# A two-layer decoder trunk: the 64-wide products of its recurrent branch dealt over more quarters of the TensorE array

**Trace summary.** The page is one execution under the profiler, slowest core; times in us unless marked ns, Lnnn a source line. Parts: engine busy times, 40 slices in busy tenths (PEclk is TensorE's granted clock), DMA queues, the critical chain, the costliest instruction groups (busy, mean ns, idle before and its releaser), DMA issues.

```text
span 761.6 us, 13286 instructions
## 1 busy us (share of the span) xinstructions
PE 730.1 (96%) x5194; PEld 631.2 (83%) x5194; DVE 474.2 (62%) x711; ACT 340.4 (45%) x569; POOL 86.8 (11%) x46
## 2 busy tenths in 40 slices
PE   5999989999999999999889998999999999999994
PEld 4999878988889889788669987899888998897883
DVE  3757967856553543776776679487465544347766
ACT  4477333456344423545334653434644433354450
POOL 4004301001000000310310132010000000005000
PEclk9999999999999999999989999999999999999998
DMA  8564432463233333446625452434433324234651
GB/s 279 181 186 121 131 111 67 149 161 110 83 93 103 94 101 113 136 146 233 192 85 179 150 167 83 139 112 118 121 109 92 92 68 139 83 113 137 219 168 56
DMA packets 66385, 99.43 MB, mean 131 GB/s; under 512 B 16826, under 2 KB 21396, under 8 KB 66324
## 3 DMA queue, kind: packets, MB, share of 16 engines
q1 hardware_dynamic: 66324, 98.59, 42.9%
HBM read 96.74 MB, written 1.84 MB: 129 GB/s over the span
## 4 chain that ended last, share of the span: by engine, by line
PE 87%; DVE 8%; ACT 1%; DMA 1%; issue 1%; POOL 0%; SPq 0%; POOLq 0%; DVEq 0%; ACTq 0%
PE pb L710 15%; PE pb L712 14%; PE pb L711 14%; PE pb L701 6%; PE pb L703 6%; PE pb L702 6%; PE wb L640 5%; PE wb L585 4%; PE wb L606 3%; DVE w_lo L934 2%; PE wb L620 2%; PE wb L596 1%; PE wb L657 1%; PE wb L650 1%; PE wb L544 1%; DVE xres L1179 1%
## 5 line engine op out<-in xcount | busy, mean ns | idle before, releaser
L934 DVE TENSOR_TENSOR w_lo<-raw,w_hi 128x1024 fp32r<-128x1024 f32 x168 | 216.9, 1306 | 105.7 <-ACT w_hi L768 104.4
L768 ACT ACTIVATE w_hi<-raw 128x1024 fp32r<-128x1024 f32 x168 | 174.7, 1046 | 166.0 <-PE pb L712 112.9
L710 PE MATMUL pb<-w_hi,xt_hi 128*128 128x512 f32 (+1 forms) x416 | 168.8, 406 | 3.8 <-POOL w_lo L1272 2.9
L712 PE MATMUL pb<-w_hi,xt_lo 128*128 128x512 f32 (+1 forms) x416 | 161.7, 389 | 0.0
L711 PE MATMUL pb<-w_lo,xt_hi 128*128 128x512 f32 (+1 forms) x416 | 161.5, 388 | 0.0
L701 PE MATMUL pb<-xt_hi,w_hi 128*128 128x256 f32 x400 | 117.2, 293 | 0.0
L703 PE MATMUL pb<-xt_hi,w_lo 128*128 128x256 f32 x400 | 114.5, 286 | 0.0
L702 PE MATMUL pb<-xt_lo,w_hi 128*128 128x256 f32 x400 | 114.5, 286 | 0.0
L710 PEld LDWEIGHTS pb<-w_hi,xt_hi 128*128 128x128 f32 x416 | 80.2, 193 | 22.4 <-ACT xt_hi L778 4.4
L712 PEld LDWEIGHTS pb<-w_hi,xt_lo 128*128 128x128 f32 x416 | 79.9, 192 | 16.6
L711 PEld LDWEIGHTS pb<-w_lo,xt_hi 128*128 128x128 f32 x416 | 80.4, 193 | 13.9
(11 more groups left out here) (213 smaller groups left out, 989.5 us busy)
## 6 DMA issues: line engine op xcount, KB each, us to landing
raw<-in_w_in SPq DMA_DIRECT2D x132, 512.0 KB, 3.8
raw<-in_w_out SPq DMA_DIRECT2D x16, 512.0 KB, 4.5
raw<-in_w_branch_a SPq DMA_DIRECT2D x8, 512.0 KB, 3.5
raw<-in_w_branch_c SPq DMA_DIRECT2D x8, 512.0 KB, 3.5
raw<-in_w_branch_b SPq DMA_DIRECT2D x8, 512.0 KB, 4.7
xres<-in_x SPq DMA_DIRECT2D x2, 512.0 KB, 4.9
raw<-in_w_in SPq DMA_DIRECT2D x4, 256.0 KB, 3.9
gate<-in_ln_g SPq DMA_DIRECT2D x2, 512.0 KB, 5.3
```

What stands on the lines that cost most here:

```text
L710: mm(o, ah, hi[:, cs], start=(first and kk == 0), stop=False)
L712: last = mm(o, al, hi[:, cs], start=False, stop=(final and kk == kn - 1))
L768: return A(w_hi[:, slot(n)], raw[:, rslot(n)], ACT.Copy).then_inc(act_done, 1)
L934: return tt(w_lo[:, slot(n)], raw[:, rslot(n)], w_hi[:, slot(n)].bitcast(f32), ALU.subtract).then_inc(dve_done, 1)
```

**Starting point.**

| what | value |
|---|---|
| time, median of 3 runs | 763.04 us (760.86 to 763.62) |
| span of the profiled execution | 761.6 us |
| PE busy | 730.1 us, 96% |
| DVE busy | 474.2 us, 62% |
| ACT busy | 340.4 us, 45% |
| POOL busy | 86.8 us, 11% |
| DMA | 99.43 MB, mean 131 GB/s |

**Task.**

```python
h = x @ w_in                                   # 1024 -> 8576 columns
oa = moba_attention(rope(qa), rope(ka), va)    # 8 heads, causal (256 tokens are one block)
ob = rwkv7_time_mix(rb, kb, vb, wlo, alo, ...)
oc = swa_sink_attention(rope(qc), rope(kc), vc, sinks)
merged = sum(sigmoid(g_i) * ((o_i * silu(z_i)) @ w_branch_i))
x = layer_norm(ALPHA * x + merged @ w_out)
```

```python
decay = exp(-DECAY_SCALE * sigmoid(w0 + tanh(w_lo) @ w_up))   # low-rank products
a     = sigmoid(a0 + a_lo @ a_up)
state = state * w_t + (state @ -kk_t) (kk_t * a_t) + v_t k_t  # 64 x 64 per head
y_t   = state @ r_t
```

**Modification.**

`WORK` loses ten of its twenty inverse fills a layer: `w1`, `t1`, `tt1`, `w2`, `tt2` exist now once for each t, and a fill holds the 16 products of both chunk parities in turn, written into the two partition halves of one bank, copied or added by one instruction of ACT or DVE over 128 partitions. `tt1` of a t is issued right behind `t1`. The waits between them name the step of the same t in place of the last one. `dec` and `icl` of one index, and the two head parities of one `rs`, are issued as pairs: one routine first waits for two banks, then takes turns between the array's row halves (and, in `rs`, its column halves), and each bank keeps its own count of completion. The gaps move: the `rs` pairs stand in gaps 25, 26, 28 and 29, where before four fills stood in gap 28.

```diff
@@ -98,16 +98,15 @@
...
-WORK += [(11, "dec", i) for i in range(2)] + [(11, "icl", i) for i in range(2)]
+WORK += [(11, kind, i) for i in range(2) for kind in ("dec", "icl")]
...
-WORK += [(24 + i // 2, "rs", i // 4, (i % 4) // 2, i % 2) for i in range(8)]
+WORK += [(24 + i // 2, "rs", i // 4, i % 2, (i % 4) // 2) for i in range(8)]
...
-for _i, (_c, _t) in enumerate([(c, t) for c in range(2) for t in range(2)]):
-    WORK += [(38 + _i // 2, "w1", _c, _t), (41 + _i // 2, "t1", _c, _t), (42 + _i // 2, "tt1", _c, _t),
-             (44 + _i // 2, "w2", _c, _t), (47 + _i // 2, "tt2", _c, _t)]
+for _t in range(2):
+    WORK += [(38 + _t, "w1", _t), (41 + _t, "t1", _t), (41 + _t, "tt1", _t), (44 + _t, "w2", _t), (47 + _t, "tt2", _t)]
...
 for _c in range(NC):
...
@@ -119,23 +118,23 @@
...
-    ("pv", "C", 1): 1, ("pv", "C", 5): 0.5, ("rs", 0, 0, 0): 1, ("rs", 0, 0, 1): 1, ("rs", 0, 1, 0): 1.5,
-    ("rs", 0, 1, 1): 1.5, ("rs", 1, 0, 0): 2.5, ("rs", 1, 0, 1): 2.5, ("rs", 1, 1, 0): 1.5, ("rs", 1, 1, 1): 1.5,
-    ("sc", "A", 4): 0.5, ("sc", "C", 2): 1, ("t1", 0, 1): 0.5, ("tt1", 1, 0): 0.5, ("tt1", 1, 1): 0.5, ("tt2", 1, 0): -1,
...
+    ("pv", "C", 1): 1, ("pv", "C", 5): 0.5, ("rs", 0, 0, 0): 1, ("rs", 0, 1, 0): 1, ("rs", 0, 0, 1): 1.5,
+    ("rs", 0, 1, 1): 1.5, ("rs", 1, 0, 0): 2.5, ("rs", 1, 1, 0): 2.5, ("rs", 1, 0, 1): 2.5, ("rs", 1, 1, 1): 2.5,
...
-    ("dve", "sub", 1): 1, ("dve", "sub", 2): 1, ("dve", "sz", "B"): 1, ("dve", "ta"): -1, ("dve", "tt1", 1, 0): -1,
...
@@ -511,12 +510,15 @@
...
-                    if l >= 0 and i >= 4:
-                        e, m = release(WORK[i - 4][1:])
-                        pe.wait_ge(done[e], at(e, *m))
-                    elif l >= 0:
-                        e, m = release([v for v in WORK if WIDX[v[1:]] % 4 == i][-1][1:])
-                        pe.wait_ge(done[e], at(e, *m, back=True))
+                    if kind == "icl" or (kind == "rs" and a[1]):
+                        return
+                    for i4 in (i, i + 1) if kind in ("dec", "rs") else (i,):
+                        if l >= 0 and i4 >= 4:
+                            e, m = release(WORK[i4 - 4][1:])
+                            pe.wait_ge(done[e], at(e, *m))
+                        elif l >= 0:
+                            e, m = release([v for v in WORK if WIDX[v[1:]] % 4 == i4][-1][1:])
+                            pe.wait_ge(done[e], at(e, *m, back=True))
                     if kind == "nxt":
...
@@ -529,13 +531,16 @@
                         pe.wait_ge(vec_in, l * 128 + 128)
                         pe.wait_ge(cst_in, 16)
                         last = tr(b[:, 0:NVEC], vrow[:, :], cst[0:NVEC, C_ID:C_ID + NVEC])
-                    elif kind in ("dec", "icl"):
-                        p0 = 0 if kind == "dec" else 64
+                    elif kind == "dec":
                         pe.wait_ge(up_in, l * 32 + 32)
                         pe.wait_ge(act_done, at("act", "ltanh"))
                         for q in range(2):
-                            last = mm(b[:, q * SEQ:(q + 1) * SEQ], up[p0:p0 + 64, (2 * a[0] + q) * P:(2 * a[0] + q + 1) * P],
-                                      lora[p0:p0 + 64, :], start=True, stop=True)
+                            for p0, bank in ((0, b), (64, wb[(i + 1) % 4])):
+                                last = mm(bank[:, q * SEQ:(q + 1) * SEQ], up[p0:p0 + 64, (2 * a[0] + q) * P:(2 * a[0] + q + 1) * P],
+                                          lora[p0:p0 + 64, :], start=True, stop=True)
+                                if q == 1:
+                                    last.then_inc(pe_done, 1)
+                        return
                     elif kind == "nss":
...
                         pe.wait_ge(act_done, at("act", *(("ksq",) if a[0] == "k" else ("cen", 1))))
@@ -609,35 +614,38 @@
                         for j in range(4):
                             last = tr(b[:, j * P:(j + 1) * P], otok[:, j * P:(j + 1) * P], ident)
                     elif kind == "rs":
-                        t, par, half = a
+                        t, half = a[0], a[2]
                         pe.wait_ge(pool_done, at("pool", "kt"))
                         pe.wait_ge(dve_done, at("dve", "kb"))
-                        p0 = 64 * par
                         for i2 in range(2):
...
-                            for c in (2 * t, 2 * t + 1):
-                                for q, src in enumerate((b_t, k_t)):
-                                    last = mm(b[rows(c), i2 * 256 + q * 128:i2 * 256 + (q + 1) * 128],
-                                              src[p0:p0 + 64, j * SEQ + c * CH:j * SEQ + (c + 1) * CH],
-                                              ar[p0:p0 + 64, (j * NC + c) * 128:(j * NC + c + 1) * 128], start=True, stop=True)
+                            for q, src in enumerate((b_t, k_t)):
+                                for p0, bank in ((0, b), (64, wb[(i + 1) % 4])):
+                                    for c in (2 * t, 2 * t + 1):
+                                        last = mm(bank[rows(c), i2 * 256 + q * 128:i2 * 256 + (q + 1) * 128],
+                                                  src[p0:p0 + 64, j * SEQ + c * CH:j * SEQ + (c + 1) * CH],
+                                                  ar[p0:p0 + 64, (j * NC + c) * 128:(j * NC + c + 1) * 128], start=True, stop=True)
+                                    if i2 == q == 1:
+                                        last.then_inc(pe_done, 1)
+                        return
                     elif kind in ("w1", "w2", "t1", "tt1", "tt2"):
-                        cp, t = a
-                        r = rows(cp)
+                        t = a[0]
...
                         if kind == "w1":
                             pe.wait_ge(t_in, l * 256 + 256)
                             pe.wait_ge(pool_done, at("pool", "lm1"))
                         elif kind == "w2":
                             pe.wait_ge(pool_done, at("pool", "lm2"))
-                            pe.wait_ge(dve_done, at("dve", "t1", 1, 1))
+                            pe.wait_ge(dve_done, at("dve", "t1", t))
                         elif kind == "tt2":
-                            pe.wait_ge(act_done, at("act", "w2", 1, 1))
-                            pe.wait_ge(dve_done, at("dve", "tt1", 1, 1))
+                            pe.wait_ge(act_done, at("act", "w2", t))
+                            pe.wait_ge(dve_done, at("dve", "tt1", t))
...
-                            pe.wait_ge(act_done, at("act", "w1", 1, 1))
+                            pe.wait_ge(act_done, at("act", "w1", t))
                         for h in range(8):
...
-                            last = mm(b[r, h * CH:(h + 1) * CH], lhs[r, o], rhs[r, o], start=True, stop=True)
+                            for r in (rows(0), rows(1)):
+                                last = mm(b[r, h * CH:(h + 1) * CH], lhs[r, o], rhs[r, o], start=True, stop=True)
                     elif kind == "cp":
                         c, t, r = a[0], a[0] // 2, rows(a[0])
                         pe.wait_ge(act_done, at("act", "vt", 1))
@@ -847,9 +855,8 @@
...
                     if kind in ("w1", "w2"):
                         if kind == "w2":
-                            act.wait_ge(dve_done, at("dve", "tt1", 1, 1))
-                        r = rows(a[0])
-                        return A(Wb[r, a[1] * 512:(a[1] + 1) * 512], b[r, :], ACT.Copy).then_inc(act_done, 1)
+                            act.wait_ge(dve_done, at("dve", "tt1", a[0]))
+                        return A(Wb[:, a[0] * 512:(a[0] + 1) * 512], b[:, :], ACT.Copy).then_inc(act_done, 1)
                     if kind == "cp":
                         return A(pch[rows(a[0]), :], b[rows(a[0]), :], ACT.Copy).then_inc(act_done, 1)
                     if kind == "cy":
@@ -1103,8 +1110,8 @@
                         return last.then_inc(dve_done, 1)
                     if kind in ("t1", "tt1", "tt2"):
                         dst = T if kind == "t1" else TT
-                        o = dst[rows(a[0]), a[1] * 512:(a[1] + 1) * 512]
-                        return tt(o, o, b[rows(a[0]), :], ALU.add).then_inc(dve_done, 1)
+                        o = dst[:, a[0] * 512:(a[0] + 1) * 512]
+                        return tt(o, o, b[:, :], ALU.add).then_inc(dve_done, 1)
                     if kind == "cu":
...
                         return nc.vector.tensor_copy(uch[rows(c), (c // 2) * W5:(c // 2 + 1) * W5], b[rows(c), :]).then_inc(dve_done, 1)
```

More of the change, by code:

```diff
@@ L131 @@
     ("act", "gate", "GA0"): -1, ("act", "gate", "GA1"): -1, ("act", "gate", "GB0"): -1, ("act", "gate", "GC1"): -1,
-    ("act", "ghi", "B"): 1, ("act", "ghi", "C"): 1, ("act", "icl", 1): 1, ("act", "pt", "A", 4): -2,
+    ("act", "ghi", "B"): 1, ("act", "ghi", "C"): 1, ("act", "pt", "A", 4): -2,
     ("act", "pt", "A", 5): -1, ("act", "qt", "Ak", 0): -1, ("dve", "bmul", "bB0"): -1, ("dve", "bmul", "bC1"): 1,
@@ L136 @@
```

(10 more changed lines are left out.)

**After the run.** Faster: a run takes 2.4% less time than it did.

The changed kernel takes 744.56 us (median of 4 runs, 743.58 to 745.29), the kernel before 763.29 in the same set; the ratio is 0.9759, with a 95% interval of 0.974 to 0.9779. The profiled execution has a span of 742.1 us. The forecast was 744.5 us, with a span of 743.0.

A forecast was written before the change was run, and what follows sets the result against it. PE was taken to set the pace, busy 730.1 of 761.6 us. The span: 761.6 - 17.2 (inverse) - 1.4 (other pairs after the stall) = 743.0; the median stands 1.4 higher, stated as 744.5, range 739.5 to 750.5.

The forecast's parts named there:

- Inverse, 8.6 a layer: Inverse fills on PE: diagonal quarters sharing a bank overlap fully, 19.5 us becoming 10.9; 17.2 us over both layers.
- Rivals 4 and 5: Inverse: shared bank keeps row halves apart, 761.5 us, chance 0.08; each quarter change empties the array, 777 us, 0.04.
- `dec`/`icl` 1.0 and `rs` 3.0 a layer: Paired products on PE: `dec`/`icl` 2.90 to 1.92 us in two lanes; `rs` 7.3 to 4.3 with four quarters.
- rival 1: In `rs`, four quarters give no more than two at once; 749.6 us by the median, chance 0.12.
- The stall: SP's bounce waits for DVE's later last `rs` step, 3.3 us later; `sub` 0 starts 0.7 later, delaying PE's `pt` A4.
- only 0.7 us a layer arrive: At `pt` A4: of PE's 3.9 us lead, 0.7 a layer survives the stall, 1.4 over both layers.
- rival 2: Behind `pt` A4: the new wait lowers the clock, 1.7 us lost a layer, 747.9 us in all; chance 0.12.
- a gain of 1.4: Over both layers: what the stall leaves of PE's lead from `dec`/`icl` and `rs`, booked as 1.4 us.
- "1.3 us are left" from `exp` C2 to `pt` C2: In the inverse: this distance loses the 2.0 us `tt1` fills between, leaving 1.3, so the 8.6 gain stays.
- `w1` had 4.0 us in place of 3.0: Before `w1`: 3.0 us of room left after the DMAs writing the inverses land, so no wait there.

The follow-up runs named there:

- `inv_rows_apart`: The changed kernel with each inverse step's eight products of row half 0 first, then those of half 1, without alternation; 759.30 us, ratio 0.9968.
- `lm1_late`: The changed kernel with POOL's `lm1` started only after DVE's `max` A5; 743.99 us, ratio 0.9754.
- `rs_gap28`: The changed kernel with its last `rs` pair back in gap 28, so DVE does its last two `rs` steps ahead of `rope`; 733.95 us, ratio 0.9643.
- `changed_again`: The changed kernel once more, unedited, timed in one set with the inverse alone; 744.38 us, ratio 0.9756.
- the inverse alone: The kernel before with only the changed `w1` to `tt2` steps, `dec`, `icl` and `rs` as before; 741.26 us, ratio 0.9732; repeated, 741.62 us, 0.9726.
- `rs_dve_first`: The changed kernel with only DVE's last two `rs` steps moved ahead of `lo` 32 and `rope`, PE's order kept; 748.85 us, ratio 0.9833.
- `rs_halves_apart`: `rs_gap28` with each `rs` pair written out row half by row half; 740.19 us, ratio 0.9701.

**Why the prediction was right, and where it was not.**

The number was right, the sign and the main term too, but two smaller terms were wrong in opposite directions, and that they nearly cancel is luck.

- **Inverse, 8.6 a layer:** the mechanism holds, with 6 x 1.08 + 2 x 2.01 = 10.5 us in place of the 10.9 that I took. The stage gives 9.31; the 0.3 beyond the fills probably lies in fewer changes between fills and tiles, which no run tests. `inv_rows_apart` shows that alternation is 7.2 of it. Rivals 4 and 5 fell: the two halves share a bank and run side by side. By the rule on row tiles and banks of the Trainium skill (TensorEngine Tiling (Array Packing), Restrictions and Gotchas) they should not; the measured 1.08 us for 32 records decides against it here. The narrower rule of the Trainium skill (PSUM — Partial Sum Buffer, PSUM bank collisions raise a hardware error), same bank and same 32 partitions, lets them, and the trace agrees.
- **`dec`/`icl` 1.0 and `rs` 3.0 a layer:** measured 0.93, and 1.09 a pair in place of 1.07. 32 records at 0.108 are 3.46 us of work in 1.09, so more than two quarters run at once; rival 1 fell.
- **The stall:** its chain was right link by link. Last `rs` step at 130.37 (I said 130.2), `sub` 0 at 138.14 (137.7), waits before `pv` A3 and `pt` A4. The late bounce is shown by `lm1_late` and `rs_gap28`. SP's eight issues took 4.46 us, not the 3.78 of before; the landing was at the short end, 2.05, and together `sub` 0 came 0.4 later than I had it.
- **The step that failed** is "only 0.7 us a layer arrive", with rival 2 priced apart from it. The low clock of rival 2 did come, in both layers, at 1.5 us each (I had 1.7), so 0.7 less 1.5 is a loss. By the stages the pairs lose 0.5 us over both layers in the changed kernel's profile and 1.8 in `changed_again`, and some 3 by the medians, where I had booked a gain of 1.4.
- **Why the sum still fits:** the inverse alone brings 21 us, of which 18.6 stand in the stages, in place of 17.2. The rest of the 21 can't be credited to the change: it is of the size by which the clock ahead of tile 25 moves a run. The two profiles of the inverse alone differ by 5.3 us in span, and by 6.1 in the stage that ends with tile 25 (the longer one is 0.9 ahead at tile 11, both layers together). The low clock adds up to 29.5 us in the profile before, 37.3 and 20.6 in these two.
- **The low clock and the new waits:** between tile 25 and `sc` C0 it shows in 13 of the 14 layers profiled in which PE waits for DVE or ACT behind the moved `rs` steps, and in none of the 14 in which it doesn't (four of these have a wait of 0.7 or 1.2 us for `exp` A2). So the low clock comes with these waits; what about them brings it, no run tells. Ahead of tile 25, where PE waits 1.8 us in every kernel, it comes in some layers and not in others, and why stays open.
- **"1.3 us are left" from `exp` C2 to `pt` C2:** it was 1.28, and `w1` had 4.0 us in place of 3.0.

**What to carry over.**

Small products gain by alternating between quarters of the array, not by standing close: interleave in the innermost loop, and let both halves write one bank at their own partitions, which also halves the copies behind them. When such a gain comes ahead of a chain through memory, look first at what starts that chain; here one number in the order, which kept the last input of the bounce where it was, was worth 6.1 us in the stages (8.8 to 10.6 by the medians, with the clock's part in them). Where the clock alone moves a profile by 5 us, read a small gain from the stage that it is in. And before an engine's steps are swapped, list everyone who waits for the steps that move back, bank releases included: `rs_dve_first` lost over 4 us to a distance of 0.55.

**What the hardware showed that I had not expected.**

- DVE and POOL. `lo` 34, one of the splits on DVE, took 3.42 us in the changed kernel in place of 1.21. POOL ran `lm1` beside it, from 130.50:

```profile
130.50 3.24 POOL L1267 TENSOR_TENSOR LM<-scm,cst 128x1024 f32<-128x1024 f32 x1 [43.15 <-DVE scm L1086]
```

  `lo` 34 began at 131.41 and ended 1.1 us after POOL did, as if it had waited and then run; with `lm1` elsewhere both `lo` took 2.35 together in place of 4.55. The Trainium skill (SBUF — State Buffer, SBUF: two separate sides) describes this as a lock that one of the two holds for a whole instruction, and the trace agrees. In the kernel before, `rope`'s first steps, which read PSUM, ran at their usual 0.69 at 129.05 and 129.65 while `lm1` ran from 126.97 to 130.20; in `rs_dve_first` the step that reads SBUF twice took 1.42 beside it.
- Records do not start in strict order between quarters. In `rs_halves_apart` the second half began 0.49 us after the first, when six of the first half's 16 records had yet to start (121.97 against 122.07 to 122.29, record by record). In `inv_rows_apart`, where the halves share a bank, a second series of records begins at 169.11 (its first lasts 267 ns, as at the start of a fill), when three of the first half's had yet to start (169.16 to 169.28). So the shared bank doesn't hold the second half back either; it starts a few records early in both, which is little beside the 1.08 that alternation in program order gives. What sets how early, no run here tells.
